# A two-layer diffusion step on eight cores: bias loads of 96 rows, squares summed by quads, scale and eps inside the root, h1 block by block

## The chip, the cores and the metric

The kernel runs as one program on the 8 cores of one Trainium2 chip. Cores 0 to 4 work on 256 latent tokens, cores 5 to 7 on 128 context tokens; each core has a share of the tokens and reads all weights for itself, and no core talks to another. The metric is the device time in microseconds of the slowest core.

## The reference

```python
for l in range(DEPTH):                      # DEPTH = 2, D_MODEL = 2048
    sh, sc, gt = adaln(cond, w_ada[l], b_ada[l])      # silu(cond) @ w_ada + b_ada, in three
    h = y * (1.0 + sc) + sh
    if l % 2 == 0:   # q,k,v,ga,bg,cg,xin,gb = split(h @ w_in, 8)
        # neighbourhood attention with a bias of relative position, and all cached keys, in one softmax
        # o_a = attention * silu(ga);  o_b = silu(gb) * bg * dwconv3(cg * xin)
        o = concat([o_a, o_b]) @ w_out
    else:            # a, b, g = split(h @ w_in, 3)
        u = dwconv31(a * sigmoid(b)) + conv_b
        u = silu(layernorm(u, ln_g, ln_b))
        o = (u * silu(g)) @ w_out
    y = layernorm(ALPHA * y + gt * o, ln_g[l], ln_b[l])
```

`layernorm` subtracts the mean over the channels and multiplies with 1 / sqrt(variance + 1e-5). All arithmetic is float32. The outputs are both groups' y and the new keys and values of the context tokens.

## The kernel before, in words

**Weights as one stream.** All weights are laid out on the host as 384 tiles of 1 MB (128 rows of 8 KB), in the order of use (`UNITS`). SyncE's queue (SP) loads them one after another into a ring of eleven slots, `raw0` to `raw10` (line 334): for tile n it waits until tile n - 11 has been used, and issues. The kinds of tiles are `ada` (the modulation, multiplied and added on DVE, lines 804 to 810), `K` and `V` (lines 459 and 462), the six wide `SECTIONS` Q, CG, XIN, BG, GB, GA, then `out0` (the first output projection), `ab` (the odd layer's a and b), `g` (its gate) and `out1`. In the wide kinds (`wide_unit`, line 369) the tokens are the stationary operand, 32 columns at a time in three groups, and the weights stream past; 82 tokens (`N0`) are carried, 52 of them the core's own (`OWN`). `NW` is 96, the three groups of 32.

**The attention** of the even layer runs between the wide tiles. ACT's queue loads, for each group of four heads, the cached keys `kcT`, the `bias` of 82 queries by 4 heads by 256 keys, and the cached values `cv` (`load_keys`, lines 638 to 640); all three count on one semaphore. Groups 0 and 1 are loaded during the K and V tiles, groups 2 and 3 when two groups of heads are done.

**Layernorms.** Channels lie on the partitions in blocks of 128; four blocks make a quad, and `QUADS` is 4. Sums over channels are TensorE multiplications with a matrix of ones (`sums`, line 547) into two banks, `B_S` for the values and `B_T` for the squares. `normalise(call)` on DVE runs three times: call 0 after the even layer, call 1 over the 32 blocks of the convolution, call 2 after the odd layer. It subtracts the mean quad by quad (line 940); ACT squares each quad (line 709). In calls 0 and 2 DVE then adds the four quads of squares into one (line 948) and TensorE sums that one; in call 1 TensorE sums each of eight quads. DVE reduces the bank (line 953), scales it and adds eps (line 954), ACT takes the root (line 715), DVE the reciprocal (line 957), and DVE scales all quads (line 962). After call 0, `h1`, the odd layer's input, is made of the scaled quads: of each four blocks DVE makes two (line 979) and ACT two (line 723). TensorE's first `ab` tiles wait for `h1` by quads. The tile before them is the last of `out0`. After call 2 the last scaling and shift are split between DVE and ACT (line 771), and SP stores the result.

Of the kernel before, what the change touches and what calls it, by code (L numbers as in the profile page):

```python
# [7 lines left out]
ALU = mybir.AluOpType  # L8
ACT = mybir.ActivationFunctionType
AX_X = mybir.AxisListType.X  # L10
F32 = mybir.dt.float32

P = 128
# [3 lines left out]
KE = E_MIX // P  # L17
HEADS = 16
TC, TL = 128, 256
# [7 lines left out]
LN_EPS = 1e-5  # L27
NEG_BIG = -1e30
# [3 lines left out]
N0 = OWN + 2 * HALO  # L32
# [7 lines left out]
NW = GROUPS * T32  # L40
Q4 = 4
QUADS = KD // Q4
# [5 lines left out]
B_TURN, B_ADA, B_S, B_T, B_O = 3, 4, 5, 6, 7  # L48
# [111 lines left out]
def program(nc, weights, xT, params, conf_w, kcache, vcache, bias_in, ident, yT, new_k, new_v):  # L160
    ctx = ExitStack()
    with ctx:
        sem = lambda name: ctx.enter_context(nc.semaphore(name))

        def sb(name, shape, dt=F32):
            return nc.alloc_sbuf_tensor(name, [P] + shape, dt)
# [17 lines left out]
        eyes = sb("eyes", [P + OWN])  # L184
        eye, fold = eyes[:, 0:P], eyes[:, P:P + OWN]
        ones = sb("ones", [P])
        stage = [sb(f"stage{a}", [CHUNK]) for a in range(GROUPS)]
        xw = sb("xw", [KD, N0])
        stat = [sb(f"stat{e}", [4]) for e in range(2)]
# [3 lines left out]
        mean, rstd = sb("mean", [N0]), sb("rstd", [N0])  # L193
# [37 lines left out]
        bias = [placed(c_at, f"bias{e}", [Q4, TL]) for e in range(2)]  # L231
# [12 lines left out]
        def over_blocks(row, n):  # L244

            return row.unsqueeze(1).broadcast_to([P, n, row.shape[1]])
# [8 lines left out]
        keys_landed = [sem(f"keys_landed{e}") for e in range(2)]  # L255
        x_landed = [sem(f"x_landed{j}") for j in range(QUADS)]
        consts_ready, cond_ready = (sem(n) for n in ("consts_ready", "cond_ready"))
# [8 lines left out]
        z_ready, sum_ready, centered, squared, energy_ready, var_ready, root_ready, scaled = (  # L266
            sem(n) for n in ("z_ready", "sum_ready", "centered", "squared", "energy_ready", "var_ready", "root_ready",
                             "scaled"))
        affine_ready = sem("affine_ready")
        h1_full = [sem("h1_full_dve"), sem("h1_full_act")]  # L270
        squares_added = sem("squares_added")
        x1_ready, sigmoid_ready, in_window, u_ready = (
            sem(n) for n in ("x1_ready", "sigmoid_ready", "in_window", "u_ready"))
        conv_done = sem("conv_done")
# [41 lines left out]
        def norm_tile(which, call):  # L316

            if (which, call) == ("z", 1):
                return uc[:, :, 0:OWN]
            t = {("z", 0): z0, ("z", 2): z1, ("sq", 0): sq0, ("sq", 1): sqc, ("sq", 2): sq1}[which, call]  # L320
            blocks, n = NORMS[call]
            return t[:].rearrange("p b n -> p (b n)")[:, 0:blocks * n].rearrange("p (b n) -> p b n", b=blocks)
# [26 lines left out]
        def _(pe):  # L349
# [176 lines left out]
            n = 0  # L526
# [15 lines left out]
            def sums(call, what, g, ready, to, quads):  # L542

                n = NORMS[call][1]
                pe.wait_ge(*ready)
                last = g == quads - 1
                mm = pe.matmul(bank[to][:, 0:Q4 * n], ones[:], norm_tile(what, call)[:, Q4 * g:Q4 * (g + 1), :],  # L547
                               start=g == 0, stop=last)
                if last:
                    mm.then_inc(sum_ready if what == "z" else energy_ready, 1)  # L550
# [2 lines left out]
                turn_wide("out0", 0, b)  # L553
            for g in range(QUADS):
                sums(0, "z", g, (z_ready, g + 1), B_S, QUADS)
            sums(0, "sq", 0, (squares_added, 1), B_T, 1)

            for s in range(AB):
                for k in range(KD):
                    if s == 0 and k % Q4 == 0:  # L560
                        for e in range(2):
                            pe.wait_ge(h1_full[e], 2 * (k // Q4 + 1))
                    wide_unit("ab", s, k, h1[:, k, :], N0)
                    if s and 1 <= k <= Q4:
                        turn_wide("ab", s - 1, k - 1)
                    if (s, k) == (2, 7):
                        sum_map(FIRST_IN_AB)
                    if s and k == 13:
                        sums(1, "z", 2 * s - 2, (conv_done, 2 * s - 1), B_S, KE // Q4)
                    if s > 1 and k == 5:  # L570
                        sums(1, "z", 2 * s - 3, (conv_done, 2 * s - 2), B_S, KE // Q4)
# [26 lines left out]
                        sums(2, "z", g - 1, (z_ready, QUADS + g), B_S, QUADS)  # L598
            turn_pending()
            sums(2, "z", QUADS - 1, (z_ready, 2 * QUADS), B_S, QUADS)  # L600
            sums(2, "sq", 0, (squares_added, 2), B_T, 1)

        @block.scalar
        def _(act):
# [28 lines left out]
            def load_keys(g):  # L633
                if g >= 2:

                    act.wait_ge(head_out, Q4 * (g - 1))
                heads = slice(Q4 * g, Q4 * (g + 1))
                act.dma_start(kcT[g % 2][:], kcache[:, heads, :]).then_inc(keys_landed[g % 2], 16)
                act.dma_start(bias[g % 2][0:N0], bias_in[:, heads, :]).then_inc(keys_landed[g % 2], 16)
                act.dma_start(cv[g % 2][:], vcache[:, CHUNK * g:CHUNK * (g + 1)]).then_inc(keys_landed[g % 2], 16)  # L640

            act.wait_ge(x_kept, QUADS)
# [62 lines left out]
            def squares(call):  # L705
                for g in range(NORMS[call][0] // Q4):
# [2 lines left out]
                    act.activation(norm_tile("sq", call)[:, q, :], norm_tile("z", call)[:, q, :], ACT.Square)\  # L709
                       .then_inc(squared, 1)  # L710

            def root(call):
                n = NORMS[call][1]
                act.wait_ge(var_ready, call + 1)
                act.activation(rstd[:, 0:n], rstd[:, 0:n], ACT.Sqrt).then_inc(root_ready, 1)

            squares(0)
            root(0)
# [56 lines left out]
        def _(dve):  # L775
# [6 lines left out]
            def step(ins):  # L782

                mark(ins)
                dve.wait_ge(dve_step, steps[0])

            dve.memset(ones[:], 1.0).then_inc(consts_ready, 1)
            dve.wait_ge(params_landed, 16)

# [133 lines left out]
            def normalise(call):  # L923


                blocks, n = NORMS[call]
                z, before = norm_tile("z", call), QUADS_BEFORE[call]

                def sum_of(b):
                    return bank[b][:, 0:Q4 * n].rearrange("p (b n) -> p n b", b=Q4)  # L930

                dve.wait_ge(sum_ready, call + 1)
                if call == 1:
                    dve.wait_ge(conv_done, KE // Q4)
                else:
                    dve.wait_ge(z_ready, QUADS * (call // 2) + QUADS)
                step(dve.tensor_reduce(mean[:, 0:n], sum_of(B_S), AX_X, ALU.add))
                for g in range(blocks // Q4):
                    q = slice(Q4 * g, Q4 * (g + 1))
                    dve.scalar_tensor_tensor(z[:, q, :], over_blocks(mean[:, 0:n], Q4), -1.0 / (blocks * P), z[:, q, :],  # L940
                                             ALU.mult, ALU.add).then_inc(centered, 1)
                if call != 1:

                    sq = norm_tile("sq", call)
                    dve.wait_ge(squared, before + 1)
                    for g in range(1, QUADS):
                        dve.wait_ge(squared, before + g + 1)
                        ins = dve.tensor_tensor(sq[:, 0:Q4, :], sq[:, 0:Q4, :], sq[:, Q4 * g:Q4 * (g + 1), :], ALU.add)
                        if g < QUADS - 1:
                            step(ins)  # L950
                    ins.then_inc(squares_added, 1)
                dve.wait_ge(energy_ready, call + 1)
                step(dve.tensor_reduce(rstd[:, 0:n], sum_of(B_T), AX_X, ALU.add))
                dve.tensor_scalar(rstd[:, 0:n], rstd[:, 0:n], 1.0 / (blocks * P), LN_EPS, ALU.mult, ALU.add)\
                   .then_inc(var_ready, 1)
                dve.wait_ge(root_ready, call + 1)
                step(dve.reciprocal(rstd[:, 0:n], rstd[:, 0:n]))
                for g in range(blocks // Q4):
                    q = slice(Q4 * g, Q4 * (g + 1))

                    dve.wait_ge(squared, before + g + 1)
                    dve.tensor_tensor(z[:, q, :], z[:, q, :], over_blocks(rstd[:, 0:n], Q4), ALU.mult).then_inc(scaled, 1)

            dve.wait_ge(mod_ready, FIRST_IN_AB)
            scale1, shift1 = mod[:, 4 * KD:5 * KD], mod[:, 3 * KD:4 * KD]
# [8 lines left out]
            dve.wait_ge(affine_ready, 1)  # L974
            for g in range(QUADS):

                dve.wait_ge(scaled, g + 1)
                for t in range(Q4 * g, Q4 * g + 2):
                    dve.tensor_scalar(h1[:, t, :], z0[:, t, :], affine_in[:, t:t + 1], affine_in[:, KD + t:KD + t + 1],
                                      ALU.mult, ALU.add).then_inc(h1_full[0], 1)  # L980
# [28 lines left out]

            normalise(1)  # L1010
            for g in range(KE // Q4):
                q = slice(Q4 * g, Q4 * (g + 1))
                dve.wait_ge(swish_ready, Q4 * (g + 1))
                taken(dve, "g", g)
                dve.tensor_tensor(uc[:, q, 0:OWN], uc[:, q, 0:OWN], sgg[:, q, :], ALU.mult).then_inc(mixed_ready, 1)

            dve.wait_ge(x1_ready, KD)
            for g in range(QUADS):
                residual(2, x1, g)
            normalise(2)  # L1020
            y = norm_tile("z", 2)
            for t in range(0, KD, 2):
                dve.wait_ge(scaled, QUADS_BEFORE[2] + t // Q4 + 1)
# [142 lines left out]
```

## Time and profile before

| | |
|---|---|
| time, median of 3 runs | 1281.79 us (1278.74 to 1284.35) |
| the profiled execution's own time | 1275.85 us |
| its span, slowest core (core 6) | 1274.1 us |
| spans of the 8 cores | 1257.0 to 1274.1 us |
| TensorE busy | 1017.7 us (80%) |
| DVE busy | 474.9 us (37%) |
| ACT busy | 101.9 us (8%) |
| moved by DMA | 411.27 MB, mean 323 GB/s |

The span runs from the first to the last instruction on one core; the profiled execution's time is a little above it. A window row of the trace gives, for a stretch in us from the span's start, its length, the busy time of each engine with its number of instructions, then the granted clock of TensorE as a share of 2.4 GHz, the mean busy share of the core's 16 DMA engines, and GB/s.

### The profile page before, as it was taken

How to read it: one execution, taken by the hardware profiler on the slowest of the kernel's cores; microseconds unless marked ns; L12 is line 12 of the kernel's file. 1: busy time of each engine (PE TensorE's matmuls, PEld its weight loads, DVE VectorE, ACT ScalarE, POOL GpSimd, SP SyncE). 2: the span in 40 equal slices, each digit the busy share in tenths (PEclk: the TensorE clock that was granted, in tenths of full speed). 3: DMA queues.
4: the chain of work that ended last, by engine and by line, in shares of the span. 5: the costliest groups of instructions: out<-in, count | busy, mean ns of one | idle time of the engine just before them, and what ended most of it. 6: DMA issues, size and time to landing. Idle time of an engine off the chain costs nothing.

```text
span 1274.1 us, 14977 instructions; the slowest of 8 cores (1257.0 to 1274.1 us)
## 1 busy us (share of the span) xinstructions
PE 1017.7 (80%) x6568; PEld 407.6 (32%) x6568; DVE 474.9 (37%) x755; ACT 101.9 (8%) x238; POOL 32.6 (3%) x60
## 2 busy tenths in 40 slices
PE   0478888786888899888899899869998887787675
PEld 0355644635532233223233222222222222232221
DVE  5577645453441122226132200032378294511002
ACT  0000000000000001010101000010100001014001
POOL 0000000000000000000000000002101001000000
PEclk9899898998889999889999999999999999999998
DMA  9999999999999999999899999987999999999994
GB/s 309 314 352 346 335 294 327 325 313 322 315 311 336 344 332 343 302 295 326 299 333 343 336 341 343 328 293 259 332 347 318 345 345 329 342 345 333 345 338 176
DMA packets 58886, 411.27 MB, mean 323 GB/s; under 512 B 6572, under 2 KB 7340, under 8 KB 9668
## 3 DMA queue, kind: packets, MB, share of 16 engines
q1 hardware_dynamic: 56160, 403.40, 94.5%
q10 hardware_dynamic: 2468, 6.47, 1.8%
q8 instruction: 52, 0.85, 0.3%
q0 software_dynamic: 192, 0.43, 0.1%
q14 instruction: 14, 0.11, 0.0%
HBM read 409.00 MB, written 1.28 MB: 322 GB/s over the span
## 4 chain that ended last, share of the span: by engine, by line
DMA 74%; PE 24%; DVE 1%; SPq 0%; ACT 0%; issue 0%; ACTq 0%
DMA raw<-weights 74%; PE bank L369 13%; PE bank L459 4%; PE bank L462 4%; PE bank L418 1%; PE bank L431 0%; SPq L334 0%; PE bank L387 0%; PE bank L396 0%; PE bank L489 0%; ACT z L771 0%; PE bank L547 0%; PE bank L511 0%; DVE acc L806 0%; DVE acc_odd L806 0%
## 5 line engine op out<-in xcount | busy, mean ns | idle before, releaser
L369 PE MATMUL bank<-raw,h 128*32 128x512 f32 (+1 forms) x3840 | 457.7, 621 | 69.1 <-DMA raw<-weights 64.8
L369 PEld LDWEIGHTS bank<-raw,h 128*32 128x32 f32 (+1 forms) x3840 | 114.1, 112 | 356.7 <-issue 243.5
L806 DVE SCALAR_TENSOR_TENSOR acc<-raw,cond,acc 128x512 f32<-128x512 f32 x168 | 125.5, 747 | 230.2 <-DMA raw<-weights 229.8
L459 PE MATMUL bank<-h,raw 128*128 128x256 f32 x512 | 129.3, 414 | 37.1 <-DMA raw<-weights 37.1
L462 PE MATMUL bank<-raw,h 128*128 128x512 f32 x256 | 126.1, 645 | 34.4 <-DMA raw<-weights 34.4
L806 DVE SCALAR_TENSOR_TENSOR acc_odd<-raw,cond,acc_odd 128x512 f32<-128x512 f32 x168 | 125.7, 748 | 0.0
L459 PEld LDWEIGHTS bank<-h,raw 128*128 128x128 f32 x512 | 104.9, 208 | 60.7 <-DMA raw<-weights 43.7
L369 PE MATMUL bank<-raw,o 128*32 128x512 f32 (+1 forms) x768 | 88.1, 595 | 8.4 <-DMA raw<-weights 8.1
L418 PE MATMUL bank<-raw,uc 128*64 128x512 f32 x256 | 63.3, 617 | 28.3 <-DMA raw<-weights 28.1
L462 PEld LDWEIGHTS bank<-raw,h 128*128 128x128 f32 x256 | 51.1, 206 | 99.6 <-issue 57.3
L989 DVE TENSOR_TENSOR products<-u,cw 128x1612 f32<-128x1612 f32 x32 | 58.5, 1829 | 61.8 <-POOL u L1051 61.8
L418 PE MATMUL bank<-raw,h 128*64 128x512 f32 x256 | 61.6, 603 | 23.6 <-DMA raw<-weights 22.8
L917 DVE TENSOR_TENSOR tmp<-bank,mod 128x328 f32<-128x328 f32 (+1 forms) x8 | 3.5, 434 | 162.6 <-PE bank L396 88.4
L990 DVE TENSOR_REDUCE uc<-products 128x52 f32<-128x1612 f32 x32 | 58.6, 1832 | 1.1
L431 PE MATMUL bank<-ones,acc 128*128 128x1 f32 x192 | 25.1, 252 | 37.4 <-DVE acc L810 24.3
L617 ACT ACTIVATE stage<-bank 128x512 f32<-128x512 f32 x33 | 19.7, 597 | 325.6 <-PE bank L369 325.6
L369 PEld LDWEIGHTS bank<-raw,o 128*32 128x32 f32 (+1 forms) x768 | 22.0, 105 | 70.6 <-issue 46.6
L850 DVE SCALAR_TENSOR_TENSOR prob<-bank,bias 82x256 f32<-82x256 f32 x16 | 6.7, 421 | 100.3 <-PE bank L490 100.3
L431 PEld LDWEIGHTS bank<-ones,acc 128*128 128x128 f32 x192 | 26.2, 203 | 44.3 <-issue 29.6
L418 PEld LDWEIGHTS bank<-raw,uc 128*64 128x64 f32 x256 | 16.7, 138 | 70.1 <-issue 33.6
L418 PEld LDWEIGHTS bank<-raw,h 128*64 128x64 f32 x256 | 16.4, 136 | 59.7 <-DMA raw<-weights 28.4
L804 DVE TENSOR_SCALAR acc<-raw,cond 128x512 f32<-128x512 f32 x24 | 11.6, 485 | 50.8 <-DMA raw<-weights 49.3
(95 smaller groups left out, 388.0 us busy)
## 6 DMA issues: line engine op xcount, KB each, us to landing
raw<-weights SPq DMA_DIRECT2D x384, 1024.0 KB, 31.2
x<-xT ACTq DMA_DIRECT2D x4, 512.0 KB, 10.0
bias<-bias ACTq DMA_DIRECT2D x4, 328.0 KB
kcT<-kcache ACTq DMA_DIRECT2D x4, 256.0 KB
cv<-vcache ACTq DMA_DIRECT2D x4, 256.0 KB
cw<-conf_w ACTq DMA_DIRECT2D x1, 496.0 KB, 9.2
new_k<-kT POOLq DMA_DIRECT2D x4, 104.0 KB, 8.5
new_v<-v ACTq DMA_DIRECT2D x4, 104.0 KB
```

The source lines that it names most:

```text
L369: mm = pe.matmul(bank[a][T32 * c:T32 * c + hi - lo, 0:CHUNK], tokens[:, lo:hi], w[:, c, :], start=k == 0, stop=k == last)
L418: mm = pe.matmul(out[side:side + NARROW, 0:CHUNK], tokens(kk), w[:, t, :], start=kk < 2, stop=kk >= Q4 * parts - 2)
L431: mm = pe.matmul(bank[B_ADA][:, Q4 * c + b:Q4 * c + b + 1], acc[c % 2][:, b * P:(b + 1) * P], ones[:, 0:1], start=True, stop=True)
L459: mm = pe.matmul(out[:, b * TL:(b + 1) * TL], w[:, t, at:at + P], h[:, kk, :], start=kk == 0 and b == 0, stop=kk == KD - 1 and b == 1)
L462: mm = pe.matmul(out[:, 0:CHUNK], h[:, kk, e * P:(e + 1) * P], w[:, t, :], start=kk == 0, stop=kk == KD - 1)
L617: act.activation(stage[a][:], bank[a][:, 0:CHUNK], ACT.Copy).then_inc(staged, 1)
L804: dve.tensor_scalar(to[:], w[:, t, :], cond[:, kk:kk + 1], None, ALU.mult).then_inc(map_step, 1)
L806: dve.scalar_tensor_tensor(to[:], w[:, t, :], cond[:, kk:kk + 1], to[:], ALU.mult, ALU.add)\
L850: dve.scalar_tensor_tensor(p[:, 0:TL], got[:, 0:TL], SCALE, bias[g % 2][0:N0, b, :], ALU.mult, ALU.add)
L917: dve.tensor_tensor(tmp[g % 2][:, :, 0:n], got, over_tokens(gates, n), ALU.mult)\
L989: step(dve.tensor_tensor(products[c % 2][:], taps, over_blocks(cw[:, c, :], OWN), ALU.mult))
L990: mark(dve.tensor_reduce(uc[:, c, 0:OWN], products[c % 2][:], AX_X, ALU.add))
```

## The change

The bias transfers have 96 rows in place of 82, filled up on the host with the masking value. In layernorms 0 and 2 TensorE sums each quad's squares when ACT has made it, as it did in layernorm 1, and DVE's additions go, with their semaphore `squares_added`. The division by the number of channels and the addition of eps move from a DVE operation into the scale and bias of ACT's root, which reads a new constant `eps`. The scaling of a quad is a function of its own, `scale(call, g)`; for call 0 it is called quad by quad, each followed by DVE's two blocks of `h1`. TensorE waits, in the first `ab` tiles, for the one block that a tile needs.

```diff
+        eps = sb("eps", [1])
...
-            sums(0, "sq", 0, (squares_added, 1), B_T, 1)
+            for g in range(QUADS):
+                sums(0, "sq", g, (squared, g + 1), B_T, QUADS)
...
-                    if s == 0 and k % Q4 == 0:
-                        for e in range(2):
-                            pe.wait_ge(h1_full[e], 2 * (k // Q4 + 1))
+                    if s == 0:
+                        pe.wait_ge(h1_full[k % Q4 // 2], 2 * (k // Q4) + k % 2 + 1)
...
-            sums(2, "sq", 0, (squares_added, 2), B_T, 1)
+            for g in range(QUADS):
+                sums(2, "sq", g, (squared, QUADS_BEFORE[2] + g + 1), B_T, QUADS)
...
-                act.dma_start(bias[g % 2][0:N0], bias_in[:, heads, :]).then_inc(keys_landed[g % 2], 16)
+                act.dma_start(bias[g % 2][0:NW], bias_in[:, heads, :]).then_inc(keys_landed[g % 2], 16)
...
+            act.wait_ge(consts_ready, 1)
+
...
-                act.activation(rstd[:, 0:n], rstd[:, 0:n], ACT.Sqrt).then_inc(root_ready, 1)
+                act.activation(rstd[:, 0:n], rstd[:, 0:n], ACT.Sqrt, bias=eps[:], scale=1.0 / (NORMS[call][0] * P))\
+                   .then_inc(root_ready, 1)
...
+            dve.memset(eps[:], LN_EPS)
...
-                if call != 1:
-
-                    sq = norm_tile("sq", call)
-                    dve.wait_ge(squared, before + 1)
-                    for g in range(1, QUADS):
-                        dve.wait_ge(squared, before + g + 1)
-                        ins = dve.tensor_tensor(sq[:, 0:Q4, :], sq[:, 0:Q4, :], sq[:, Q4 * g:Q4 * (g + 1), :], ALU.add)
-                        if g < QUADS - 1:
-                            step(ins)
-                    ins.then_inc(squares_added, 1)
                 dve.wait_ge(energy_ready, call + 1)
-                step(dve.tensor_reduce(rstd[:, 0:n], sum_of(B_T), AX_X, ALU.add))
-                dve.tensor_scalar(rstd[:, 0:n], rstd[:, 0:n], 1.0 / (blocks * P), LN_EPS, ALU.mult, ALU.add)\
-                   .then_inc(var_ready, 1)
+                dve.tensor_reduce(rstd[:, 0:n], sum_of(B_T), AX_X, ALU.add).then_inc(var_ready, 1)
                 dve.wait_ge(root_ready, call + 1)
                 step(dve.reciprocal(rstd[:, 0:n], rstd[:, 0:n]))
-                for g in range(blocks // Q4):
...
+            def scale(call, g):
+
+                blocks, n = NORMS[call]
+                z = norm_tile("z", call)
+                q = slice(Q4 * g, Q4 * (g + 1))
+                dve.wait_ge(squared, QUADS_BEFORE[call] + g + 1)
+                dve.tensor_tensor(z[:, q, :], z[:, q, :], over_blocks(rstd[:, 0:n], Q4), ALU.mult).then_inc(scaled, 1)
...
             for g in range(QUADS):
 
+                scale(0, g)
                 dve.wait_ge(scaled, g + 1)
...
-        b = np.full((N0, HEADS, TL), NEG_BIG, np.float32)
-        b.transpose(0, 2, 1)[inside] = a["rpb"][0][:, dr[inside], dc[inside]].T
+        b = np.full((NW, HEADS, TL), NEG_BIG, np.float32)
+        b[0:N0].transpose(0, 2, 1)[inside] = a["rpb"][0][:, dr[inside], dc[inside]].T
```

For calls 1 and 2 the scalings of all quads still come in one loop, behind `normalise`.

## Rows read from the trace of the kernel before

**Rows 1.** The page: its head, its DMA line, and the engines of the last chain.
```profile
span 1274.1 us, 14977 instructions; the slowest of 8 cores (1257.0 to 1274.1 us)
...
DMA packets 58886, 411.27 MB, mean 323 GB/s; under 512 B 6572, under 2 KB 7340, under 8 KB 9668
...
DMA 74%; PE 24%; DVE 1%; SPq 0%; ACT 0%; issue 0%; ACTq 0%
```

**Rows 2.** Windows of core 6 (PE, PEld, DVE, ACT, POOL busy, clock, DMA share, GB/s).
```profile
200.00:320.00 120.00, 95.84 (x340) 62.91 (x339) 55.74 (x90) 3.26 (x6) 0.75 (x1) 0.94 1.00 323
320.00:360.00 40.00, 33.48 (x105) 20.32 (x103) 17.81 (x29) 1.09 (x2) 0.75 (x1) 0.91 0.94 304
360.00:540.00 180.00, 153.36 (x1160) 49.19 (x1163) 45.06 (x92) 12.40 (x27) 0.00 (x0) 0.93 0.99 331
540.00:560.00 20.00, 15.88 (x117) 5.05 (x113) 5.45 (x12) 1.08 (x3) 0.00 (x0) 0.79 0.90 287
560.00:600.00 40.00, 37.16 (x319) 13.95 (x315) 20.66 (x46) 4.66 (x11) 0.00 (x0) 1.00 0.98 319
600.00:620.00 20.00, 13.83 (x121) 4.48 (x117) 2.65 (x8) 1.31 (x4) 0.00 (x0) 1.00 0.82 271
620.00:840.00 220.00, 199.94 (x1686) 59.97 (x1682) 33.91 (x76) 17.25 (x38) 0.00 (x0) 0.97 1.00 338
840.00:870.00 30.00, 20.20 (x134) 6.24 (x130) 14.97 (x36) 7.93 (x17) 8.45 (x16) 0.83 0.60 212
870.00:1240.00 370.00, 304.31 (x2112) 93.67 (x2104) 148.22 (x136) 42.11 (x108) 17.90 (x32) 0.99 1.00 338
```

**Rows 3.** Windows of core 6 inside two dips, and where the stream ends.
```profile
611.00:615.00 4.00, 3.03 (x28) 0.75 (x32) 0.00 (x0) 0.00 (x0) 0.00 (x0) 1.00 0.19 78
855.00:866.00 11.00, 6.49 (x30) 1.64 (x34) 7.85 (x21) 3.88 (x10) 6.97 (x13) 0.54 0.13 54
1256.00:1258.00 2.00, 1.70 (x8) 0.29 (x4) 0.00 (x0) 0.00 (x0) 0.00 (x0) 1.00 0.25 107
```

**Rows 4.** Bias loads: the page's issues, their line, ACT's queue in 234 to 244.
```profile
bias<-bias ACTq DMA_DIRECT2D x4, 328.0 KB
...
L639 ACTq DMA_DIRECT2D bias<-bias x4: 318/374/623, 216.8 to 585.6; - x4
...
q10 hardware_dynamic: 42, 0.17, 4.5%
```

**Rows 5.** Timeline, 840 to 868 us: start, us, engine, line, operation, count, idle before.
```profile
842.90 2.78 PE L369 MATMUL bank<-raw,o 128*32 128x512 f32 x24 [0.66 <-DMA raw<-weights]
...
855.45 1.16 PE L547 MATMUL bank<-sq,ones 128*128 128x328 f32 x2 [3.83 <-DVE sq L948]
...
858.42 1.73 DVE L962 TENSOR_TENSOR z<-z,rstd 128x328 f32<-128x328 f32 x4
...
860.07 1.94 DVE L979 TENSOR_SCALAR h<-z,affine_in 128x82 f32<-128x82 f32 x8
...
860.67 49.19 PE L369 MATMUL bank<-raw,h 128*32 128x512 f32 x432 [4.07 <-DVE h L979]
...
866.08 0.33 SPq L334 DMA_DIRECT2D raw<-weights  x1
```

**Rows 6.** Timeline of the last 16 us.
```profile
1258.21 1.94 PE L418 MATMUL bank<-raw,uc 128*64 128x512 f32 x8 [0.51 <-DMA raw<-weights]
...
1264.29 1.23 ACT L709 ACTIVATE sq<-z 128x208 f32<-128x208 f32 x4 [3.50 <-DVE z L940]
...
1265.54 1.28 ACT L715 ACT_TABLE_LOAD   x1
...
1266.30 1.06 PE L547 MATMUL bank<-sq,ones 128*128 128x208 f32 x2 [2.87 <-DVE sq L948]
```

**Rows 7.** Window of core 3, 600 to 620 us.
```profile
600.00:620.00 20.00, 17.04 (x140) 5.49 (x140) 4.69 (x10) 2.34 (x6) 0.00 (x0) 0.91 1.00 378
```

More of the change, by code:

```diff
@@ L270, in program @@
         h1_full = [sem("h1_full_dve"), sem("h1_full_act")]
-        squares_added = sem("squares_added")
         x1_ready, sigmoid_ready, in_window, u_ready = (
@@ L941, in normalise @@
                                              ALU.mult, ALU.add).then_inc(centered, 1)
-                if call != 1:
-                    sq = norm_tile("sq", call)
-                    dve.wait_ge(squared, before + 1)
-                    for g in range(1, QUADS):
-                        dve.wait_ge(squared, before + g + 1)
-                        ins = dve.tensor_tensor(sq[:, 0:Q4, :], sq[:, 0:Q4, :], sq[:, Q4 * g:Q4 * (g + 1), :], ALU.add)
-                        if g < QUADS - 1:
-                            step(ins)
-                    ins.then_inc(squares_added, 1)
                 dve.wait_ge(energy_ready, call + 1)
-                step(dve.tensor_reduce(rstd[:, 0:n], sum_of(B_T), AX_X, ALU.add))
-                dve.tensor_scalar(rstd[:, 0:n], rstd[:, 0:n], 1.0 / (blocks * P), LN_EPS, ALU.mult, ALU.add)\
-                   .then_inc(var_ready, 1)
+                dve.tensor_reduce(rstd[:, 0:n], sum_of(B_T), AX_X, ALU.add).then_inc(var_ready, 1)
                 dve.wait_ge(root_ready, call + 1)
                 step(dve.reciprocal(rstd[:, 0:n], rstd[:, 0:n]))
-                for g in range(blocks // Q4):
-                    q = slice(Q4 * g, Q4 * (g + 1))
-                    dve.wait_ge(squared, before + g + 1)
-                    dve.tensor_tensor(z[:, q, :], z[:, q, :], over_blocks(rstd[:, 0:n], Q4), ALU.mult).then_inc(scaled, 1)
+            def scale(call, g):
[4 more added lines that the diff above has]
+                dve.tensor_tensor(z[:, q, :], z[:, q, :], over_blocks(rstd[:, 0:n], Q4), ALU.mult).then_inc(scaled, 1)
             dve.wait_ge(mod_ready, FIRST_IN_AB)
@@ L1011, in _ @@
             for g in range(KE // Q4):
+                scale(1, g)
+            for g in range(KE // Q4):
                 q = slice(Q4 * g, Q4 * (g + 1))
@@ L1020, in _ @@
             normalise(2)
+            for g in range(QUADS):
+                scale(2, g)
             y = norm_tile("z", 2)
@@ L1137 @@
         else:
-            b = np.full((N0, HEADS, TL), NEG_BIG, np.float32)
+            b = np.full((NW, HEADS, TL), NEG_BIG, np.float32)
             b[:, :, 0:TC] = 0.0
```

## The prediction

> **What bounds the kernel now.** I read the page first. The core that ends last spans 1274.1 us; its chain is 74% weight transfers and 24% TensorE work, and it moves 411.27 MB at 323 GB/s [rows 1]. So this is a kernel fed by one stream of 384 weight tiles of 1 MB through eleven `raw` slots, and the question is when that stream is not at full flow. The page's slices say "9" nearly everywhere, which hides it, so I asked for busy times in unequal stretches, cut where the slices dipped.
>
> There [rows 2] the DMA share is 1.00 in three long stretches (200 to 320, 620 to 840, 870 to 1240 us), the last two at 338 GB/s. In the other six it is short: 40 us x 0.06 = 2.4, 180 x 0.01 = 1.8, 20 x 0.10 = 2.0, 40 x 0.02 = 0.8, 20 x 0.18 = 3.6 and 30 x 0.40 = 12.0 us. Together 22.6 us in which transfer engines stood idle, although the weights still to come would have kept them all busy.
>
> Then I asked what the dips look like inside [rows 3]. In 855 to 866 us the share is 0.13 and the core moves 54 GB/s. Two of sixteen engines are 0.125 of them, so exactly two engines work, at 54/2 = 27 GB/s each, and fourteen have nothing to do; the dip at 611 to 615 us has fallen towards the same figure. These two engines are late, and every weight tile needs its share from each of them. After 870 us no dip comes again, and the stream's last stretch dies off in about 2 us at a mean share of 0.25. Two engines that were slow by nature would fall behind again over those 370 us. They don't: they were given extra work, once, before 600 us.
>
> What gave it? The one large transfer that isn't of 128 rows and falls into that time is the bias load: 82 rows of 4 KB, issued four times on ACT's queue from 216.8 to 585.6 us [rows 4]. 82 is 2 x 41; it has no divisor between 3 and 16. If the rows are dealt out in equal parts, only two engines can take them. Looking at ACT's queue 17 to 27 us after the first issue, one finds 42 packets of 0.17 MB, so 4 KB each, bias rows, at 4.5% of sixteen engines, which is 0.7 of one engine [rows 4]. A load of 328 KB over sixteen engines would be 20 KB for each and gone long before. Two engines that alternate between bias rows and weight rows look just like this.
>
> **Part 1, bias loads of 96 rows.** Now: two engines get 41 x 4 KB x 4 loads = 672 KB each. After: 96 rows are 6 for each of sixteen, 6 x 4 KB x 4 = 98 KB each. The late pair loses 574 KB. I size that in two ways.
>
> By the idle time: the fourteen engines idle 22.6 us now [rows 2]. With nobody late they carry on, and the 14 added rows cost 14 x 4 KB x 4 = 0.23 MB at 338 GB/s = 0.7 us. Gain 21.9 us.
>
> By the late pair itself, which is the stream's true bound because it is busy all through: at full flow an engine moves 338/16 = 21.1 GB/s, so 574 KB are 27.2 us. But when the others idle the pair runs at 27 rather than 21.1 GB/s [rows 3]. The idle time of fourteen is 22.6 x 16/14 = 25.8 us, in which it gains 25.8 x 5.9 = 152 KB, or 7.2 us, that it will no longer gain. 27.2 - 7.2 = 20.0 us.
>
> I take the middle, 21.0 us, and keep 20.0 and 21.9.
>
> This supposes that 96 rows go to sixteen engines, which no transfer in the trace shows; the 128-row weights do (share 1.00). With eight engines each would carry 12 x 4 x 4 KB = 196 KB, 98 KB more than the even share: 4.7 us of lateness, well inside eleven tiles in flight, so I would keep all but about 5 us of the gain. The Trainium skill, DMA: Bandwidth & Descriptors, section "Why a DMA increments its semaphore by 16 and not by 1", has a rule for it: on SP's and ACT's queues a transfer uses the largest number of engines up to 16 that divides its slowest dimension, which makes 2 of 82 rows and 16 of 96. The trace agrees as to 82 (two engines busy); by the rule the case of eight falls away.
>
> Would the stall between the output projection and the odd layer now empty the ring? The last `out0` tile landed at 842.90 [rows 5]; ten tiles were then under way and an eleventh slot was given back when TensorE had used it. A tile at 338 GB/s is 1.049/338 = 3.1 us, so an even stream has work to about 842.9 + 11 x 3.1 = 877 us. The first `ab` tile is used up, and SP issues again, at 866.08 [rows 5]. Margin 11 us: the whole stall lies behind transfers. The 12 us of dip there were the fourteen engines out of work early, not the stall as such.
>
> Can TensorE follow a stream without gaps? In 620 to 840 us it did, at share 1.00 and 338 GB/s, with the last of the attention between the wide tiles; it was busy 199.94 of 220 us [rows 2].
>
> **Part 2, the squares.** In the first layernorm the squares of four quads took DVE three additions, and TensorE's only sum of squares ran from 855.45 for 1.16 us at half clock (mean granted clock 0.54 in 855 to 866 us [rows 3]). Now each quad is summed as it comes: TensorE is busy from the first square on, and the last sum ends about 0.7 to 1.2 us earlier. Scale and eps inside the root save one DVE operation with its hand-over, 0.2 us. Then `h1`: now four scalings (1.73 us from 858.42) come before the first `h1` block at 860.07, and TensorE starts at 860.67, 2.25 us after the first scaling began [rows 5]. After: one scaling (0.43), one block (0.24), hand-overs 0.15, about 0.85 us. That saves 1.4. Sum 2.3 to 2.8 us, all of it hidden by the 11 us of margin; it counts nothing here, and would count in full if the ring did run dry. The new waits stand in TensorE's queue ahead of `ab` units that need `h1` anyway. With `h1` coming block by block, the second block is there 0.24 us after the first, while the first tile takes TensorE from 860.67 to about 866, so the added waits cost nothing either; ACT's new wait is for a constant written at the start. In the middle layernorm the one dropped operation lies under the weight stream.
>
> At the end nothing hides it. The last tile is multiplied at 1258.21; 15.9 us follow [rows 6]. Squares on ACT run 1264.29 to 1265.52, TensorE's sum 1266.30 to 1267.36 [rows 6]. Summing by quads, three are done or under way when the last square is out at 1265.52; the last takes 0.6 us at full clock (an estimate, from the row's 1.06) or the 1.06 at half that this row shows, with some queueing behind the third: end between 1266.2 and 1267.0. Gain 0.4 to 1.0, and 0.2 for the operation, but the root's table is there only at 1265.54 + 1.28 = 1266.82 [rows 6], which caps it. 0.6 to 1.2, I take 0.9. Not below nothing: the same four squares, one matmul at most behind the last of them.
>
> **Sum.** Span 1274.1 - 21.0 - 0.9 = 1252.2 us; the profiled execution lasts 1275.85, so about 1254.0. Its before stands 5.9 us under the median of the runs, 1281.79. The same 21.9 us off the median give 1259.9; I say 1260.
>
> **Rivals.** *A shared limit takes part of it back.* When core 6 was short in 600 to 620 us, core 3 moved 378 GB/s [rows 7] against 338 at full flow, so what one core leaves is partly used by others, and the gaps are not pure loss. Core 6 lay 67 GB/s under full flow there and core 3 40 above it, so six tenths of the loss came back elsewhere. If that holds for all short stretches before 840 us (10.6 us of idle), 6.4 us of the gain go; at 840 to 870 all cores come to the same stall of the same program, and nobody profits. Gain 15.5: 1266. The Trainium skill, DMA: Bandwidth & Descriptors, section "Specifications", puts the memory's limit at about 358 GB/s for a core, as half of what two share; core 3's 378 is above that half, so a neighbour's share can be borrowed. By that figure the stream could not be faster than 411.5/358 = 1149 us, an estimate far below the time here, so it binds nothing in the sum.
>
> *The two late engines have another cause.* Then part 1 changes nothing, the pair stays busy through the stall, and only the tail's 0.9 us remain: 1281. For it: no row names an engine. Against it: onset after the bias loads, 4 KB packets 20 us late, none after 870 us.
>
> *Slower: with every core streaming without a gap, the rate per core drops.* The gaps now relieve the memory. If full flow fell from 338 to the 323 GB/s that the stretch 200 to 320 us shows at share 1.00 [rows 2], 411.5 MB would take 1274 rather than 1217 us: +57 against -22, so 1317. It decides from a drop of 1.8% (22/1217), to 332 GB/s. Against it: from 870 to 1240 us the stream has no gap at all and holds 338 [rows 2].
>
> *TensorE becomes the bound* between 360 and 840 us: it would eat up to the 10.6 us that lie there, 1270; the 0.91 busy share at full flow speaks against it.
>
> **Chances.** Forecast (gain 18 to 26) 0.74; shared limit or TensorE takes part (gain 8 to 18) 0.15; another cause, no change 0.07; slower 0.04. 0.5% is 6.4 us, about what a measurement of this kernel can tell from no change. So faster 0.89, same 0.07, slower 0.04. The forecast's own range is 1256 to 1264, and the median of few runs moves by some 3 us (1278.74 to 1284.35). The range takes in the shared limit: 1253 to 1270.
>
> **What would show it.** The stretches around 340, 550 and 610 us and 840 to 870 us at share 1.00 with nowhere a 0.13; SP's issues not interrupted at 866; ACT's queue without 4 KB packets 20 us after a bias issue; in the tail four sums of squares and no DVE additions, 15.9 us down to 15.0. Wrong it would be if the two-engine dips stay after other work, or if the share is 1.00 all through but the rate is under 332 GB/s.

## The result, and the profile after

The changed kernel takes 1262.13 us (median of 4 runs, 1261.59 to 1263.54) where the kernel before takes 1280.41 (4 runs, 1278.74 to 1284.35): ratio 0.9855, 95% interval [0.9828, 0.9881], 18.3 us faster. The forecast was 1260 and 21.9 us. Times below are medians of all runs; ratios and intervals leave out the few executions in a slower state, in which most cores of one die had a lower granted clock or the whole run was over 1.5% above the fastest.

The page after, against [rows 1]; the span fell from 1274.1 to 1259.9 us, and the fastest core is now only 6.6 us ahead of the slowest, where it was 17.1.

```profile
span 1259.9 us, 14998 instructions; the slowest of 8 cores (1253.3 to 1259.9 us)
...
DMA packets 58998, 411.50 MB, mean 327 GB/s; under 512 B 6628, under 2 KB 7396, under 8 KB 9780
...
DMA 69%; PE 28%; DVE 1%; SPq 1%; ACT 0%; issue 0%; ACTq 0%; DVEq 0%
```

Windows of the slowest core after (core 2), the stretches of [rows 2], columns as there, one of them left out, and the 24 us before the last weight matmul:

```profile
200.00:320.00 120.00, 98.68 (x344) 65.73 (x345) 58.60 (x95) 3.26 (x6) 0.75 (x1) 0.91 1.00 315
320.00:360.00 40.00, 37.22 (x120) 21.72 (x119) 19.85 (x33) 1.08 (x2) 0.75 (x1) 0.96 1.00 323
360.00:540.00 180.00, 156.60 (x1257) 49.84 (x1259) 45.95 (x96) 13.49 (x30) 0.00 (x0) 0.95 1.00 339
540.00:560.00 20.00, 19.04 (x170) 7.20 (x166) 7.80 (x18) 3.25 (x7) 0.00 (x0) 1.00 0.99 344
...
600.00:620.00 20.00, 17.07 (x136) 5.48 (x136) 7.72 (x16) 3.13 (x7) 0.00 (x0) 0.91 1.00 341
620.00:840.00 220.00, 195.97 (x1619) 59.36 (x1619) 36.33 (x85) 21.81 (x46) 5.93 (x13) 0.97 1.00 338
840.00:870.00 30.00, 30.00 (x284) 8.12 (x280) 3.42 (x6) 0.00 (x0) 1.10 (x4) 1.00 1.00 336
870.00:1240.00 370.00, 312.77 (x1902) 96.02 (x1896) 148.69 (x136) 42.21 (x108) 17.01 (x32) 0.91 0.98 335
1219.70:1243.70 24.00, 17.43 (x76) 5.23 (x74) 0.75 (x2) 0.60 (x1) 0.00 (x0) 1.00 0.65 236
```

The dips are gone: 0.94, 0.90, 0.82 and 0.60 have become 1.00, 0.99, 1.00 and 1.00. A new one stands at the very end, 0.65 over 24 us, where the kernel before fell off in two microseconds [rows 3]; it is also why the last stretch has 0.98. More on it below.

The page now gives the bias loads a time from issue to landing, 13.5 us (12.7 to 17.7), where it gave none before. ACT's queue 20 to 30 us after the first of them was issued (at 216.4 us) carries 23 packets of 1.3 KB on the mean, and by the landing times none is a bias row; before, 17 to 27 us after the issue, 42 packets of 4 KB on the mean were still going [rows 4]:

```profile
bias<-bias ACTq DMA_DIRECT2D x4, 384.0 KB, 13.5
...
q10 hardware_dynamic: 23, 0.03, 0.7%
```

### The profile page after: what moved, and what is told of

It is laid out like the page before. It is cut to its first block, busy times and chain, and to the rows that moved or that the text cites. A ratio compares the mean times of both kernels' runs of the same rounds, so it can differ in the third digit from the quotient of the medians.

```text
span 1259.9 us, 14998 instructions; the slowest of 8 cores (1253.3 to 1259.9 us)
## 1 busy us (share of the span) xinstructions
PE 1038.0 (82%) x6580; PEld 416.4 (33%) x6580; DVE 473.5 (38%) x747; ACT 102.4 (8%) x238; POOL 30.3 (2%) x60
## 2 busy tenths in 40 slices
DMA packets 58998, 411.50 MB, mean 327 GB/s; under 512 B 6628, under 2 KB 7396, under 8 KB 9780
## 4 chain that ended last, share of the span: by engine, by line
DMA 69%; PE 28%; DVE 1%; SPq 1%; ACT 0%; issue 0%; ACTq 0%; DVEq 0%
DMA raw<-weights 69%; PE bank L369 18%; PE bank L459 3%; PE bank L418 2%; PE bank L462 2%; PE bank L547 1%; PE bank L387 1%; SPq L334 0%; PE bank L431 0%; DVE acc L811 0%; DVE acc_odd L811 0%; PE bank L489 0%; DVE z L925 0%; ACT z L775 0%; PE bank L396 0%
## 5 line engine op out<-in xcount | busy, mean ns | idle before, releaser
L369 PE MATMUL bank<-raw,h 128*32 128x512 f32 (+1 forms) x3840 | 472.8, 641 | 48.0 <-DMA raw<-weights 44.7
L369 PEld LDWEIGHTS bank<-raw,h 128*32 128x32 f32 (+1 forms) x3840 | 118.0, 114 | 344.8 <-issue 261.5
L462 PE MATMUL bank<-raw,h 128*128 128x512 f32 x256 | 123.4, 636 | 27.7 <-DMA raw<-weights 27.7
L418 PE MATMUL bank<-raw,h 128*64 128x512 f32 x256 | 65.7, 640 | 19.2 <-DMA raw<-weights 18.5
L418 PEld LDWEIGHTS bank<-raw,h 128*64 128x64 f32 x256 | 17.1, 143 | 58.2 <-DMA raw<-weights 26.5
L809 DVE TENSOR_SCALAR acc<-raw,cond 128x512 f32<-128x512 f32 x24 | 11.6, 484 | 54.7 <-DMA raw<-weights 48.6
## 6 DMA issues: line engine op xcount, KB each, us to landing
bias<-bias ACTq DMA_DIRECT2D x4, 384.0 KB, 13.5
cv<-vcache ACTq DMA_DIRECT2D x4, 256.0 KB, 18.1
```

The source lines that it names most:

```text
L369: mm = pe.matmul(bank[a][T32 * c:T32 * c + hi - lo, 0:CHUNK], tokens[:, lo:hi], w[:, c, :], start=k == 0, stop=k == last)
L418: mm = pe.matmul(out[side:side + NARROW, 0:CHUNK], tokens(kk), w[:, t, :], start=kk < 2, stop=kk >= Q4 * parts - 2)
L462: mm = pe.matmul(out[:, 0:CHUNK], h[:, kk, e * P:(e + 1) * P], w[:, t, :], start=kk == 0, stop=kk == KD - 1)
L809: dve.tensor_scalar(to[:], w[:, t, :], cond[:, kk:kk + 1], None, ALU.mult).then_inc(map_step, 1)
```

## The experiments

They ran on other chips than the first comparison, so each is read against the kernel before as measured beside it on the same chip. That kernel took 1262.85 us beside experiments 1 to 4, 1266.22 beside 5 to 8, 1263.3 beside 9 to 11 and 1264.58 beside 12, which ran on the chip of 1 to 4 again.

**1. 96 rows alone, in the kernel before.**

```diff
-                act.dma_start(bias[g % 2][0:N0], bias_in[:, heads, :]).then_inc(keys_landed[g % 2], 16)
+                act.dma_start(bias[g % 2][0:96], bias_in[:, heads, :]).then_inc(keys_landed[g % 2], 16)
```

(and the host's array with it). 

> The kernel before, with bias loads of 96 rows and nothing else of the change. My theory (two late transfer engines): all of the gain is here, ratio 0.983 to 0.988 to the kernel before, no stretch with a DMA share near 0.13, and the stall between out0 and ab covered by transfers in flight. Rival (the shorter stall at the layernorm and the shorter tail make the gain): ratio 0.997 to 1.000.

Measured: 1252.00 us, ratio 0.9917 [0.9906, 0.9929]. That is a clear gain, but smaller than either range had it: not the 0.983 to 0.988 of the theory, and far from the rival's 0.997. No 20 us stretch between 20 and 1220 us has a share under 0.95, on any core.

**2. The rest alone: the changed kernel with 82 rows.** The edit puts `N0` back for `NW` in the bias load and in the host's array. 

> The changed kernel with bias loads of 82 rows again. My theory: the first layernorm's stall is 2 to 3 us shorter, but the two late engines are busy all through it, so nothing comes of it; the tail is not shorter (in the changed kernel it was 16.2 us from the last weight matmul, 15.9 before). Ratio 0.998 to 1.001. Rival: the layernorm work brings a third or more of the gain, 0.995 or less.

Measured: 1264.72 us, ratio 1.0009 [0.9997, 1.0021]: nothing. In its first layernorm (core 6) the values' sum is reduced at 837.95 and the first `ab` tile starts at 844.67, 6.7 us; before, the same piece took from 851.65 to 860.67, 9.0 us. The stall is 2.3 us shorter, as worked out, while two engines are still late:

```profile
837.95 0.50 DVE L942 TENSOR_REDUCE mean<-bank 128x82 f32<-128x328 f32 x1 [0.91 <-PE bank L547]
839.61 2.47 PE L547 MATMUL bank<-sq,ones 128*128 128x328 f32 x8 [1.70 <-ACT sq L710]
...
844.67 30.82 PE L369 MATMUL bank<-raw,h 128*32 128x512 f32 x240 [2.58 <-DVE h L976]
```

The window at the same place, same kernel and core, share 0.13 and 55 GB/s:

```profile
845.00:849.00 4.00, 4.00 (x28) 0.92 (x24) 3.18 (x10) 2.55 (x7) 4.00 (x9) 0.66 0.13 55
```

**3. 86 rows (2 x 43)**, otherwise the kernel before. 

> The kernel before with bias loads of 86 rows, 2 x 43, nothing else. If the number of engines follows from the divisors, still two engines, each with 16 KB more per load: 64 KB more in all, 3 us at 21 GB/s less what is gained back, ratio 1.000 to 1.003, dips at a share of 0.13 as before. Rival (the padding itself, or that more rows than 82 are loaded, brings the gain): ratio below 0.99.

Measured: 1265.92 us, 1.0017 [1.0007, 1.0028]. Padding as such brings nothing; two engines are late as before, here on core 3:

```profile
848.00:856.00 8.00, 4.76 (x32) 1.24 (x36) 6.48 (x18) 3.14 (x9) 6.40 (x12) 0.61 0.12 50
```

**4. 88 rows (8 x 11)**, otherwise the kernel before. 

> The kernel before with bias loads of 88 rows, 8 x 11. By the divisors eleven engines carry 8 rows each, 131 KB over four loads where an even share of sixteen is 90 KB: 2 us of lateness at most, swallowed by the tiles in flight. Ratio 0.983 to 0.990, like 96 rows, no share of 0.13. Rival (only a multiple of 16 spreads; else two engines or one): like before, 1.00.

Measured: 1252.7 us, 0.9922 [0.9910, 0.9934], like 96 rows and again short of the theory's range (0.983 to 0.990). So it isn't the multiple of 16 that counts but that many engines share the rows. The share tells how many: in the first layernorm five engines run out of work before the others. On core 7 the share stands at 0.68 for five microseconds, and eleven of sixteen would be 0.6875; two engines would be 0.13:

```profile
829.00:834.00 5.00, 1.45 (x2) 0.49 (x2) 3.10 (x8) 1.68 (x6) 1.13 (x1) 0.50 0.68 280
```

The time does not suffer: on the mean core this costs 3 us more of idle engine time between 200 and 1220 us than with 96 rows (6.0 against 3.0 us), and the two ratios are alike.

**5. The change again.** 

> The changed kernel once more, on the chip of the next three. On another chip its ratio was 0.9855, while 96 rows alone gave 0.9917 here. If the rest of the change is worth nothing, this run gives 0.990 to 0.993 as 96 rows alone did. If the rest works once the transfers are even, 0.985 to 0.989.

Measured: 1254.62 us, 0.9899 [0.9870, 0.9927]. It overlaps experiment 1; with experiment 2 the reading is that the rest is worth nothing that can be measured, with the transfers even or not. (The whole change and the rows alone were not measured beside each other.) Where it runs matters more: the whole change saves 18.3 us in the first comparison, in which the kernel before took 1280.41 us, and 11.6 here, where it took 1266.22. Why, no run shows.

**6. 83 rows, a prime**, otherwise the kernel before. 

> The kernel before with bias loads of 83 rows, a prime: by the divisors one transfer engine takes everything, 83 x 4 KB x 4 loads = 1360 KB where an even share is 85 KB. 1275 KB at 21 GB/s are 61 us of lateness on one engine, more than the eleven tiles of the ring hold (34 us), so the others stand idle for long and the one sets the time: my theory 20 to 35 us slower than before, ratio 1.016 to 1.028, with stretches at a DMA share of 0.06. Rival (the rows' number does not matter, or the memory's limit sets the time): ratio 1.00.

Measured: 1289.85 us, 23.6 us slower for one more row by the medians; ratio 1.0165 [1.0120, 1.0209], or 21 us. In its first layernorm (core 7) the share is one engine in sixteen, 0.0625, and that engine moves 26 to 27 GB/s:

```profile
870.00:874.00 4.00, 1.43 (x2) 0.47 (x2) 2.12 (x5) 0.68 (x3) 0.14 (x1) 0.50 0.06 27
872.00:878.00 6.00, 2.50 (x12) 0.59 (x16) 4.85 (x15) 3.15 (x9) 4.14 (x8) 0.50 0.06 26
```

This settles the cause. 82 and 86 rows: two engines late; 83: one; 88: eleven share the load, and it is no longer seen in the time; 96: nobody late. The time goes with it. The Trainium skill, DMA: Bandwidth & Descriptors, section "Why a DMA increments its semaphore by 16 and not by 1", has the rule that a transfer from SP's or ACT's queue uses the largest number of engines up to 16 that divides its slowest dimension, here the rows; that makes 2 of 82 and of 86, 1 of 83, 11 of 88 and 16 of 96. The traces agree as to the first four (shares 0.13, 0.12, 0.06 and 0.68); of the 96 rows no row here counts the engines, only that nobody is late.

**7. 4000 more instructions on POOL**, in the changed kernel.

```diff
+            for _ in range(4000):
+                pool.wait_ge(x_landed[0], 16)
             for t in range(KD):
```

> The changed kernel with 4000 more waits, all fulfilled, on POOL while it is idle. The changed kernel's engines end their stream up to 8 us apart where before it was 2. Theory: instruction fetches (52 packets of 16 KB) go to few transfer engines and make them late; 4000 more instructions are some 16 more packets, 256 KB, so the last engine ends up to 12 us later and the run is 5 to 12 us slower. Rival: the fetches are spread, or the engines' own speeds differ: less than 1 us.

Measured: 0.9899 [0.9863, 0.9934], the very ratio of the change beside it (experiment 5), where the theory wanted 5 to 12 us more. The queue whose packets rose was q14, from 14 packets and 0.11 MB to 29 and 0.24 MB, half the bytes expected; q8 kept its 52. Idle engine time before the last weight matmul (24 us, mean of the cores) was 5.5 us against 7.5 in experiment 5. The theory falls.

**8. new_v with 48 rows**, in the changed kernel: the last four rows of each core's new values are not stored.

```diff
-                    act.dma_start(new_v[:, CHUNK * g:CHUNK * (g + 1)],
-                                  v[FIRST_OWN:FIRST_OWN + OWN, 0, CHUNK * g:CHUNK * (g + 1)]).then_inc(v_stored, 16)
+                    act.dma_start(new_v[0:48, CHUNK * g:CHUNK * (g + 1)],
+                                  v[FIRST_OWN:FIRST_OWN + 48, 0, CHUNK * g:CHUNK * (g + 1)]).then_inc(v_stored, 16)
```

> The changed kernel with 48 of new_v's 52 rows stored; the last four rows of each core are left out. 52 rows go to 13 engines, 8 KB for each of them in each of four stores, 32 KB in all, or 1.5 us; 48 go to 16. Theory (the thirteen are the late ones at the end): up to 1.5 us faster, ratio to the changed kernel 0.999, idle engine time at the end down from 7.5 to 6 us. Rival: no difference there.

Measured: 0.9903 [0.9873, 0.9932], idle at the end 6.2 us. No difference that can be told from the runs' own.

**9. Work for TensorE in the tail**, in the changed kernel.

```diff
             sums(2, "z", QUADS - 1, (z_ready, 2 * QUADS), B_S, QUADS)
+            pe.matmul(bank[2][:, 0:CHUNK], ones[:], raw[0][:, 0:CHUNK], start=True, stop=True)
```

> The changed kernel with one more 128x512 multiplication on TensorE, into an unused bank, between the last layernorm's sum of values and its first sum of squares. In the changed kernel the four sums of squares take 3.0 us there at half clock and end 2.2 us after the last square. Theory: the clock falls because TensorE idles there; with work in the gap it holds, the four sums end 0.7 us after the last square, and the tail from the last weight matmul shrinks from 16.0 to 14.6 us. Rival: the clock falls all the same: 16.0 or, if the added work is in the way, 16.4. The time itself moves by 0.1% at most.

Measured: 0.9930 [0.9907, 0.9952]. The tail, from the start of the last weight matmuls to the end of the span, is 15.2 us on the mean of the cores; in experiments 10 and 11, measured beside it without the added work, it is 16.1. The middle of the tail of the changed kernel (core 2 of the first comparison), and of this one (core 3):

```profile
1249.80 1.24 ACT L710 ACTIVATE sq<-z 128x208 f32<-128x208 f32 x4 [3.50 <-DVE z L945]
1250.23 3.04 PE L547 MATMUL bank<-sq,ones 128*128 128x208 f32 x8 [1.29 <-ACT sq L710]
...
1253.31 0.38 DVE L948 TENSOR_REDUCE rstd<-bank 128x52 f32<-128x208 f32 x1 [2.69 <-PE bank L547]
1253.72 0.34 ACT L718 ACTIVATE rstd<-rstd,eps 128x52 f32<-128x52 f32 x1 [1.38 <-DVE rstd L948]
```

```profile
1238.61 1.02 PE L601 MATMUL bank<-raw,ones 128*128 128x512 f32 x2
...
1239.63 1.24 ACT L711 ACTIVATE sq<-z 128x208 f32<-128x208 f32 x4 [3.50 <-DVE z L946]
1240.06 1.67 PE L547 MATMUL bank<-sq,ones 128*128 128x208 f32 x8 [0.43 <-ACT sq L711]
```

Four sums take 1.67 instead of 3.04 us and end 0.9 instead of 2.2 us after the last square. So it is on five cores, with tails of 14.7 to 14.9 us; on cores 0, 2 and 4 the clock fell during them even so (2.60 to 2.79 us, tails of 15.7 to 15.9).

**10 and 11. 88 rows, and 90 rows (15 x 6)**, in the changed kernel. 

> The changed kernel with bias loads of 88 rows. With 96 rows the engines end the stream with 5.5 to 7.5 us of idle engine time, with 88 rows in the kernel before it was 4.7. If the engines that come last are among the five that then get no bias rows (each spared 98 KB, 4.7 us), the idle time at the end is 2 to 3 us less than with 96 rows in the same call and the last tile lands up to 2 us earlier. Rival (the spread has nothing to do with which engines carry the bias): the same as with 96 rows.

 

> The changed kernel with bias loads of 90 rows, 15 x 6: fifteen engines carry what they carry with 96 rows, one carries none. If that one engine is alone the last, the last tile lands up to 4 us earlier; if several come last, by less than 1 us. Ratio to the kernel before 0.986 to 0.991.

Measured: 0.9903 [0.9882, 0.9923] and 0.9930 [0.9911, 0.9949], the second outside the 0.986 to 0.991 expected of it; idle at the end 5.5 and 6.9 us, against 7.2 in experiment 9 with 96 rows beside them. For 88 rows that is 1.7 us less, not the 2 to 3 expected. The intervals overlap; inconclusive.

**12. 88 rows with the added work of experiment 9.** 

> The changed kernel with both: bias loads of 88 rows and the one added multiplication that fills TensorE's gap in the tail. If 88 rows keep the engines' ends closer and the tail is 15.2 us as with the added work alone, a ratio to the kernel before of 0.987 to 0.991, 1 to 2 us under the changed kernel. Rival (neither shows in the time): 0.990 to 0.993.

Measured: 0.9912 [0.9897, 0.9926], tail 15.4 us, idle at the end 6.3 us. Neither shows in the time, and no version tried beats the changed kernel by more than can be measured. On the same chip 88 rows in the kernel before had 0.9922 (experiment 4) and 96 rows 0.9917: the bias rows alone give all that was found there.

## Why the prediction was right, and where not

**Right: the cause and the place.** As far as the intervals can tell, the whole gain comes from the bias rows; the dips are gone, the stall at the first layernorm is covered by tiles in flight (experiment 1 has the old, long stall and no dip), TensorE follows, and the other part saves 2.3 us there for nothing (experiment 2). The rival "slower" is out: from 880 to 1200 us the mean core moves 338.4 GB/s before and 338.5 after.

**Luck in the number.** 1262.13 us lies in the stated range, but the terms behind it were further off than the result. The 18.3 us are 9.5 that the mean core gained, where the sum had 21.9; 4.7 by which the cores end closer together, for which the sum had no term; and 4.1 because the profiled execution before, at 1275.85, was faster than any of its timed runs. Beside the experiments no version saved more than 12 us by the medians (the whole change 11.6, experiment 5), which is the gain of 8 to 18 to which I gave 0.15. The next three paragraphs take the terms one by one.

**Too large: "the late pair by itself".** The step was 27.2 us for 574 KB at 21.1 GB/s, less 7.2 us because the pair runs at 27 GB/s while the others idle. If all transfers but the bias loads are dealt out evenly, the pair moved, on the mean core, (411.27 - 1.34)/16 + 0.67 = 26.29 MB by the last weight matmul, at 1250.7 us, which is 21.0 GB/s; after, an engine moves 411.50/16 = 25.72 MB by 1241.2 us, 20.7. The pair had been 1.4% faster over the whole run, 18 us and not 7.2. This only puts the 9.5 us in the terms of that step; where they went is next.

**Too large: "by the idle time".** The idle time between 200 and 1220 us did go, from 20.5 to 2.4 us on the mean core, 18.1 us. Two things are known to have taken part of it back. 0.7 us for the added rows was foreseen. Idle time in the last 24 us before the last weight matmul rose from 2.4 to 7.5 us, 5.1, which was not. That leaves 12.3, and 9.5 were measured in the profiled executions. The last 2.8 us are not placed; I put them down to the rate of the transfers, the rival "a shared limit takes part of it back". That such a limit exists the trace before shows twice: in core 3's 378 GB/s beside core 6's dip [rows 7], and at its end. Between 1250 and 1256 us five of the cores have a share of 0.20 or less, and core 6's engines, as busy as ever, move 422 GB/s in place of 338:

```profile
1250.00:1256.00 6.00, 4.64 (x20) 1.46 (x22) 0.00 (x0) 0.00 (x0) 0.00 (x0) 1.00 1.00 422
```

So what one core leaves is used by others, and comes back as a loss when nobody leaves anything. How much that was is less sure. In the 20 us stretches of share 1.00 between 20 and 1220 us the rate is 339.1 to 339.6 GB/s in the three experiments with late engines (2, 3 and 6) and 337.0 to 338.6 in the nine without; in the first comparison it is 336.3 before and 336.0 after. From experiment 3 to experiment 1 the profiled mean core loses 16.0 us of idle time and gains only 3.8, but over all the runs behind their ratios it gains 8.5 (1255.6 to 1247.1). With 3.7 us more idle time at the end and 0.5 for ten more rows, some 3 us are then left for the rate, as in the first comparison. It was no rival to the forecast but a small term of the sum.

**Missed: that the slowest core counts.** With late engines the cores end far apart: slowest minus mean is 7.4 us before and 7.5 in experiment 3; 2.7 after and 2.9 in experiment 1. Over the runs beside the experiments it is 6.0 to 7.7 us in the kernel before and 3.2 to 3.4 in experiments 1 and 5. So 4.7 us of the 14.2 us by which the longest span fell are evening out, and 9.5 the mean. This made up for over a third of what the sum had too much.

**Wrong: the tail's 0.9 us.** It is 15.94 us after and 15.98 before on the mean of the cores, and beside the experiments 15.9 with the old tail (1, 3, 4 and 6) against 16.1 to 16.3 with the new one (2, 5, 7, 8, 10 and 11): there the change costs 0.2 us and more. The step that failed is "the last takes 0.6 us at full clock (an estimate, from the row's 1.06) or the 1.06 at half that this row shows, with some queueing behind the third": it has one sum in the way where there were four. At half clock each takes 3.04/4 = 0.76 us while squares come every 0.31, so all four queue and end 2.2 us after the last square, where the additions and one sum took 1.8 [rows 6]. The root with eps and scale takes 0.34 us instead of 0.25; with it the saved operation is down to 0.1. The clock is the cause. Over these sums it is 0.52 on core 2 of the changed kernel. In the same execution core 5 kept 1.00, and there they take 1.67 us and the tail is 14.8:

```profile
1249.43 1.67 PE L547 MATMUL bank<-sq,ones 128*128 128x208 f32 x8 [1.29 <-ACT sq L710]
```

Experiment 9 gave five cores of eight that time, and its mean tail is 0.9 us shorter than that of experiments 10 and 11.

**Open: the uneven end.** After the change the sixteen engines finish up to some 10 us apart: on core 2 the share falls from 0.90 (1230 to 1232 us) to 0.06 (1240 to 1242 us). Three kernels whose engines but one or two run empty at the first layernorm end with 2.4, 2.8 and 3.0 us of idle (before, experiments 3 and 6), the changed kernel and its variants without late engines with 5.5 to 7.5, and 96 and 88 rows in the kernel before with 6.5 and 4.7. That would fit a drift which the stall used to reset; against it stands experiment 2, which has the stall and the two late engines and ends with 5.2. Neither the added packets of experiment 7 nor the four rows less of experiment 8 moved the end by more than 2 us. Which engines are late at the end the trace doesn't tell, and an empty queue in the middle of an otherwise even stream was not tried.

## What to carry to other kernels

When all transfer engines look busy, cut the windows at the dips and multiply the share by sixteen: a whole number of busy engines that stays for several microseconds is a transfer dealt out unevenly. Here one row more in it (83) cost 1.7% of the time, and six or fourteen more (88, 96) saved 0.8%. The padding was one edit; the rework of the layernorms beside it gave nothing that could be measured. Size such a gain by the time of the mean core and not by the idle time of one: what one core leaves in a gap is partly used by the others; and the time is that of the slowest core, which can move by more than the mean. And in a tail that nothing hides, cutting a sum into four costs four prices at the clock that the idle engine has by then.

## What the runs showed of the hardware that was not expected

- A lone transfer engine moves 26 to 27 GB/s (experiment 6), two move 54 [rows 3], and each of sixteen moves 21 when all cores run at full flow (338/16) but 26 when most other cores have finished (422/16).
- With one late engine (experiment 6) 1275 KB more than its even share, 61 us at 21 GB/s by estimate, cost only 35.2 us against the changed kernel (medians, 1289.85 against 1254.62).
- In the profiled executions cores streaming without late engines end within 4 to 12 us of each other (after, experiments 1, 4, 5 and 7 to 12), with one or two late engines within 11 to 17 (before, experiments 2, 3 and 6).
- TensorE's granted clock was 0.52 of 2.4 GHz over the last four sums on core 2 of the changed kernel, that is near its lower level of 1.2 GHz, although the engine had 1.1 us of transpositions and 0.6 us of sums shortly before. One added multiplication of 1.02 us held it at 1.00 on five cores, not on cores 0, 2 and 4.
